# A product-key expert layer: 16 tokens' first projection by gathered rows, 48 tokens' gates by one-hot products, low halves in one subtraction

**Profiler page.** The page is one execution under the profiler, slowest core; times in us unless marked ns, Lnnn a source line. Parts: engine busy times, 40 slices in busy tenths (PEclk is TensorE's granted clock), DMA queues, the critical chain, the costliest instruction groups (busy, mean ns, idle before and its releaser), DMA issues.

```text
span 970.0 us, 18017 instructions
## 1 busy us (share of the span) xinstructions
PE 959.7 (99%) x6807; PEld 918.2 (95%) x6807; DVE 808.9 (83%) x1575; ACT 542.7 (56%) x953; POOL 491.0 (51%) x315
## 2 busy tenths in 40 slices
PE   8999999999999999999999999999999999999997
PEld 8898799999999999999998888889999999999997
DVE  5988776456999999999988787768898899989987
ACT  7775456546555555554465565555555555555556
POOL 1001001001488888888888888827478882333310
PEclk9999999999999999999999999999999999999999
DMA  9699764534537787878778878878999999999992
GB/s 317 217 318 323 255 231 160 188 90 152 194 67 205 165 225 168 214 170 203 204 192 208 193 181 185 204 201 305 331 359 336 339 354 378 351 372 343 391 326 98
DMA packets 134265, 235.61 MB, mean 243 GB/s; under 512 B 38624, under 2 KB 87520, under 8 KB 133824
## 3 DMA queue, kind: packets, MB, share of 16 engines
q1 hardware_dynamic: 97552, 208.66, 64.2%
q0 software_dynamic: 36224, 25.70, 14.3%
q10 hardware_dynamic: 432, 0.57, 0.2%
HBM read 216.38 MB, written 17.97 MB: 242 GB/s over the span
## 4 chain that ended last, share of the span: by engine, by line
PE 54%; POOL 32%; issue 7%; DVE 3%; DMA 2%; ACT 1%; ACTq 0%; POOLq 0%; DVEq 0%
POOL wmap L478 32%; PE acc L1693 11%; PE bank L1693 11%; PE acc L1437 11%; PE bank L1694 5%; PE acc L1694 5%; PE acc L1419 4%; PE acc L1420 2%; PE acc L1423 1%; DVE wsp L891 1%; PE bank L1535 1%; DMA wblk<-wmap 1%; DMA wmap<-gate,widx 1%; PE bank L1390 1%; PE acc L1425 1%
## 5 line engine op out<-in xcount | busy, mean ns | idle before, releaser
L478 POOL DMA_INDIRECT wmap<-gate,widx x192 | 321.0, 1672 | 90.2 <-issue 59.4
L760 ACT ACTIVATE hl<-raw 128x1024 fp32r<-128x1024 f32 x192 | 202.8, 1058 | 86.9 <-PE bank L1659 41.6
L1142 DVE TENSOR_TENSOR hl<-raw,hl 128x1024 fp32r<-128x1024 f32 x99 | 120.9, 1221 | 24.9 <-ACT hl L760 24.6
L501 POOL DMA_INDIRECT vg<-v,idx_v x48 | 79.7, 1659 | 111.8 <-DVE acc_s L1283 90.8
L1626 PE MATMUL bank<-xt,hl 128*128 128x256 f32 x480 | 135.9, 283 | 0.0
L1627 PE MATMUL bank<-xt,hl 128*128 128x256 f32 x480 | 135.7, 283 | 0.0
L1628 PE MATMUL bank<-xt,hl 128*128 128x256 f32 x480 | 135.7, 283 | 0.0
L1149 DVE TENSOR_TENSOR hl<-raw,hl 128x512 fp32r<-128x512 f32 x186 | 119.4, 688 | 16.9 <-ACT hl L760 15.6
L1693 PE MATMUL bank<-whl,hl 128*128 128x416 f32 x380 | 121.0, 368 | 0.7 <-DVE acc L1291 0.7
L1693 PE MATMUL acc<-whl,hl 128*128 128x416 f32 x380 | 121.6, 370 | 0.1
L1658 PE MATMUL bank<-xt,hl 128*128 128x512 f32 x288 | 102.4, 399 | 0.0
(11 more groups left out here) (306 smaller groups left out, 2390.1 us busy)
## 6 DMA issues: line engine op xcount, KB each, us to landing
raw<-u_t SPq DMA_DIRECT2D x128, 512.0 KB, 4.6
raw<-v SPq DMA_DIRECT2D x128, 512.0 KB, 6.1
wmap<-zeros SPq DMA_DIRECT2D x6, 2048.0 KB, 11.6
wblk<-wmap SPq DMA_DIRECT2D x62, 192.0 KB, 6.3
wraw<-w_in SPq DMA_DIRECT2D x9, 1024.0 KB, 9.2
wraw<-w_pq SPq DMA_DIRECT2D x8, 1024.0 KB, 5.3
wraw<-w_ck SPq DMA_DIRECT2D x4, 1024.0 KB, 8.2
wraw<-w_cv SPq DMA_DIRECT2D x4, 1024.0 KB, 6.7
```

The costliest lines, as they stand in the source:

```text
L478: nc.gpsimd.indirect_dma_start(out=wmap, out_offset=bass.IndirectOffsetOnAxis(ap=set_ranks(widx, k)[:, h, r:r + 1], axis=0), in_=set_ranks ...
L760: nc.scalar.activation(eslot(k, 0, second), raw[:, k // 2, k % 2], ACT.Copy).then_inc(ready, 1)
L1142: V.tensor_tensor(eslot(k, 1, second), raw[:, k // 2, k % 2], eslot(k, 0, second).bitcast(F32), ALU.subtract).then_inc(ready, 1)
```

**Starting point.**

| | before |
|---|---|
| time, median of 3 runs | 971.55 us (971.28 to 972.2) |
| profiled execution: its span | 970.0 us |
| TensorE busy | 959.7 us (99%) |
| VectorE busy | 808.9 us (83%) |
| ScalarE busy | 542.7 us (56%) |
| GpSimd busy | 491.0 us (51%) |
| chain that ended last | TensorE 54%, GpSimd 32%, issue 7%, VectorE 3% |
| DMA, mean | 243 GB/s |

**Task.**

```python
def peer_ffn(xn, w_q, sub_keys, u, v):
    ...
    q = (t @ w_q).reshape(T, PEER_HEADS, 2, PEER_HALF)
    s = jnp.einsum('thpd,hpnd->thpn', q, sub_keys).astype(jnp.float32)
    s_top, i_top = lax.top_k(s, PEER_TOPK)
    ...
    best_s, pos = lax.top_k(cand_s, PEER_TOPK)
    ids = jnp.take_along_axis(cand_i, pos, axis=-1).reshape(T, PEER_HEADS * PEER_TOPK)
    gates = jax.nn.softmax(best_s, axis=-1).reshape(T, PEER_HEADS * PEER_TOPK)
    ...
        act = jax.nn.gelu(jnp.einsum('td,ted->te', x_c, u[ids_c]), approximate=False)
        return jnp.einsum('te,ted->td', g_c.astype(x_c.dtype) * act, v[ids_c])
```

**Patch.** The last 16 of the sparse tokens leave the u products, whose matmuls become 240 columns wide (UT) for every key; the form with 512 columns and its wide_sum are gone. Their dot products with u are taken from gathered rows: GpSimd issues 16 gathers of 128 rows each, woven into its last scatters, and VectorE takes each product and sum in one operation (u_dot) against replicated token rows, at keys 92 to 120; the activation dump keeps 32 tokens. Two row buffers serve the gathers. The tokens with one-hot gates grow from 16 to 48, so from 4 groups to 12, now every third key from key 84, with one buffer for the one-hot matrices instead of two; the scattered tokens fall from 192 to 160. The low part of a u key is one subtraction of 1024 columns instead of two of 512.

```diff
+UT = T - NSB
-HT = 64
+HT = 32
-SETS = ((0, 0, 64, 8), (0, 64, 64, 8), (1, 0, 32, 4), (1, 32, 32, 4))
+SETS = ((0, 0, 64, 8), (0, 64, 64, 8), (1, 0, 32, 4))
-HALVES = 0
-WIDE0 = 80
-ROUTE0 = 95
+LATE0 = 76
+ROUTE0 = 84
+RSTEP = 3
+HALVES_TO = 0
+XREP_KEY, DOT0 = 90, 92
+NUG = 2
...
+            def u_rows(c):
+                if c == 0:
+                    pool.wait_ge(s_sbk, 64)
+                    pool.wait_ge(s_xg, 1)
+                if c >= NUG:
+                    pool.wait_ge(s_dot, c - NUG + 1)
+                nc.gpsimd.indirect_dma_start(out=ug[c % NUG][:], out_offset=None, in_=urow,
+                                             in_offset=bass.IndirectOffsetOnAxis(ap=idx_v[:, NDA + c:NDA + c + 1], axis=0)).then_inc(s_ug[c % NUG], 16)
...
+                            if b == len(BATCHES) - 1 and r % 2:
+                                u_rows((nr * (h - h0) + r) // 2)
...
-            def wide_sum(j):
-                dve.wait_ge(s_um, j + 1)
-                if j >= WIDE0 + 2:
-                    dve.wait_ge(s_ua, j - 1)
-                V.tensor_reduce(acc[:, j % 2, 0:T], ubank(j)[:].rearrange("p (a t) -> p t a", a=2), X, ALU.add).then_inc(s_us, 1)
-
-            parts, batches = PARTS0, EARLY
+            def u_dot(c):
+                dve.wait_ge(s_ug[c % NUG], 16 * (c // NUG + 1))
+                row = ug[c % NUG]
+                V.scalar_tensor_tensor(row[:], row[:], 1.0, xrep[:], ALU.mult, ALU.mult,
+                                       accum_out=dots[:, c:c + 1]).then_inc(s_dot, 1)
+
+            parts, batches, dot = PARTS0, EARLY, 0
             for j in range(KEYS):
-                if j >= WIDE0:
-                    wide_sum(j)
-                if HALVES <= j < KEYS - 4:
+                if j < HALVES_TO:
                     split_low_halves(j % 4, s_ul, (s_uh, j + 5))
                 elif j < KEYS - 4:
                     split_low(j % 4, s_ul, (s_uh, j + 5))
...
+                if dot < NDB and j == dot_key(dot):
+                    u_dot(dot)
+                    dot += 1
...
                 for c in range(DC):
-                    pe.matmul(dst, uh[:, c], xt[:, c, 0], start=(c == 0), stop=False)
-                    pe.matmul(dst, uh[:, c], xt[:, c, 1], start=False, stop=False)
-                    last = pe.matmul(dst, ul[:, c], xt[:, c, 0], start=False, stop=(c == DC - 1))
+                    pe.matmul(dst, uh[:, c], xt[:, c, 0, 0:UT], start=(c == 0), stop=False)
+                    pe.matmul(dst, uh[:, c], xt[:, c, 1, 0:UT], start=False, stop=False)
+                    last = pe.matmul(dst, ul[:, c], xt[:, c, 0, 0:UT], start=False, stop=(c == DC - 1))
...
-            def u_key_wide(slot, dst):
...
-            for j in range(WIDE0, KEYS):
+            for j in range(LATE0, KEYS):
                 pe.wait_ge(s_ul, j + 1)
-                if j < WIDE0 + 4:
-                    pe.wait_ge(s_ua, j - 3)
-                else:
-                    pe.wait_ge(s_us, j - WIDE0 - 3)
-                u_key_wide(j % 4, ubank(j)[:])
+                pe.wait_ge(s_ua, j - 3)
+                u_key(j % 4, ubank(j)[:, 0:UT])
```

More of the change, by code:

```diff
@@ L74 @@
 FMA0, NVG = 12, 3
-NZERO = 6
+NZERO = 5
 WBK = 2
 NWB = KEYS // WBK
-SETS = ((0, 0, 64, 8), (0, 64, 64, 8), (1, 0, 32, 4), (1, 32, 32, 4))
+SETS = ((0, 0, 64, 8), (0, 64, 64, 8), (1, 0, 32, 4))
+TILE_SETS = ((0, 1), (2,))
 BATCHES = ((0, 0, 1), (0, 1, 3), (0, 3, 5), (0, 5, PH), (1, 0, 3), (1, 3, PH))
@@ L81, with build @@
 PARTS0 = 14
-HALVES = 0
-WEAVE = 92
-WIDE0 = 80
+WEAVE = 80
+LATE0 = 76
 RUN = 7
 GAINS = 6
-ROUTE0 = 95
-def build(nc, x, mem, par, wa, wx, w, keys_t, u_t, v, wmap, adump, sgate, sidx, xres, out):
+ROUTE0 = 84
[3 more added lines that the diff above has]
+NUG = 2
+def build(nc, x, mem, par, wa, wx, w, keys_t, u_t, urow, v, g_row, wmap, adump, sgate, sidx, xres, xrows, out):
     ctx = ExitStack()
@@ L101, in build @@
         K = 1024
-        act_s = at("act_s", 0, [KEYS, NS])
+        act_s = at("act_s", 0, [KEYS, NSA])
+        xrep = at("xrep", 16 * K, [D])
+        ug0 = at("ug0", 20 * K, [D])
         act_w = at("act_w", 24 * K, [KEYS, DT])
@@ L132, in build @@
         zeros = at("zeros", m + 4 * K, [512])
-        oh_i = at("oh_i", m, [2, GRP, P])
-        oh_j = at("oh_j", m + 4 * K, [2, GRP, P])
+        oh_i = at("oh_i", m, [GRP, P])
+        oh_j = at("oh_j", m + 2 * K, [GRP, P])
+        ug1 = at("ug1", m + 4 * K, [D])
         m += 8 * K
         kt3 = at("kt3", m, [3, OT])
[L137 to L146, removed]
+        gate_s = at("gate_s", m + 576, [NSD])
+        idx_v = at("idx_v", m + 768, [NSD], U32)
+        idx_a = at("idx_a", m + 960, [NDA], U32)
+        late = at("late", m + 1152, [2, OT])
+        aw_s = at("aw_s", m + 1536, [NSD])
+        w_s = at("w_s", m + 1728, [NSD])
+        stage_g = at("stage_g", m + 1920, [PH * TOPK])
+        stage_i = at("stage_i", m + 2432, [PH * TOPK], U32)
+        wblk = at("wblk", m + 1920, [2, WBK, WT])
+        sel = at("sel", m + 4480, [NS])
+        dots = at("dots", m + 4672, [NDB])
         cand = at("cand", m, [256])
@@ L154, in build @@
         dest = at("dest", m + 3 * K + 512, [PH * TOPK])
-        m += 4 * K + 512
-        gate = at("gate", m, [WT]); m += 768
-        widx = at("widx", m, [WT], U32); m += 768
+        m += 4 * K + 640
+        gate = at("gate", m, [WT]); m += 640
+        widx = at("widx", m, [WT], U32); m += 640
         tcol = at("tcol", m, [8]); m += 32
@@ L232, in build @@
         s_fold, s_shift = sem("s_sparse_folded"), sem("s_sparse_shifted")
-        s_us = sem("s_u_halves_added")
         s_stg, s_sst, s_sbk, s_ix = (sem(n) for n in (
             "s_sparse_staged", "s_sparse_stored", "s_sparse_back", "s_sparse_index"))
-        s_ag = [sem(f"s_act_gathered{i}") for i in range(-(-NSD // ACTB))]
+        s_ag = [sem(f"s_act_gathered{i}") for i in range(NDA // ACTB)]
         s_vg = [sem(f"s_v_rows{i}") for i in range(NVG)]
+        s_ug = [sem(f"s_u_rows{i}") for i in range(NUG)]
+        s_xrd, s_xrb, s_dot, s_dg = (sem(n) for n in ("s_x_rows_stored", "s_x_rows_back", "s_u_dot", "s_dot_gelu"))
+        s_xg = sem("s_x_rows_gained")
         s_ysp = sem("s_y_sparse")
@@ L322, in placed, with group_at, dot_key @@
         def placed(j):
-            return GRP * max(0, min(NGRP, (j - ROUTE0) // 2 + 1))
+            return GRP * max(0, min(NGRP, (j - ROUTE0) // RSTEP + 1))
+        def group_at(j):
+            g, rest = divmod(j - ROUTE0, RSTEP)
+            return g if rest == 0 and 0 <= g < NGRP else None
+        def dot_key(c):
+            return DOT0 + 15 * c // 8
+        ug = (ug0, ug1)
         block = ctx.enter_context(nc.Block())
@@ L358, in _ @@
                     sp.dma_start(keys[:], keys_t).then_inc(s_keys, 16)
+            sp.wait_ge(s_xs, 4 * TT)
+            sp.dma_start(xrows, xs[P - NSB:P, 1]).then_inc(s_xrd, 16)
             sp.wait_ge(s_pv, 8 + 4)
@@ L364, in _ @@
             sp.dma_start(xres, flat(xrt[:])).then_inc(s_xd, 16)
-            ad = adump.rearrange("(i j t) o -> i j (t o)", i=KEYS, t=NS)
+            ad = adump.rearrange("(i j t) o -> i j (t o)", i=KEYS, t=NSA)
             def dump(j0, j1):
@@ L379, in _ @@
                                          near[t0:t0 + nt, :].rearrange("t (r c) -> t r c", c=nc_)).then_inc(s_sst, 16)
-                if j == 96:
+                if j == XREP_KEY:
+                    sp.wait_ge(s_rt, TT * PH)
+                    sp.wait_ge(s_xrd, 16)
+                    for r in range(P // NSB):
+                        sp.dma_start(xrep[NSB * r:NSB * r + NSB], xrows).then_inc(s_xrb, 16)
+                    sp.dma_start(ug0[:], g_row.broadcast_to([P, D])).then_inc(s_xrb, 16)
+                if j == 93:
                     sp.wait_ge(s_sst, 64)
@@ L472, in _ @@
                 for h in range(h0, h1):
-                    for k in (2 * t, 2 * t + 1):
+                    for k in TILE_SETS[t]:
                         nr = SETS[k][3]
@@ L480, in _ @@
                                 in_=set_ranks(gate, k)[:, h, r:r + 1], in_offset=None, compute_op=ALU.add).then_inc(s_sca[k], 16)
+                            if b == len(BATCHES) - 1 and r % 2:
+                                u_rows((nr * (h - h0) + r) // 2)
+            for c in range(2 * (BATCHES[-1][2] - BATCHES[-1][1]), NDB):
+                u_rows(c)
             for k, (_, _, _, nr) in enumerate(SETS):
@@ L490, in act_rows @@
             def act_rows(c0, c1):
-                for c in range(c0, min(c1, NSD)):
+                for c in range(c0, min(c1, NDA)):
                     nc.gpsimd.indirect_dma_start(out=aw_s[:, c:c + 1], out_offset=None, in_=adump,
@@ L762, in gelu @@
             def gelu(j):
-                if j < WIDE0:
-                    act.wait_ge(s_um, j + 1)
-                    u = ubank(j)
-                else:
-                    act.wait_ge(s_us, j - WIDE0 + 1)
-                    u = acc[:, j % 2]
+                act.wait_ge(s_um, j + 1)
+                u = ubank(j)
                 n = placed(j)
```

(92 more changed lines are left out.)

**Effect.** Change in run time: +2.5%.

The changed kernel takes 995.25 us (median of 4, 992.7 to 997.43) against 971.51 us for the kernel before: a ratio of 1.0246, 95% interval 1.0227 to 1.0266, so 24 us slower.

A forecast was written before the change was run, and what follows sets the result against it. TensorE was taken to bound all u keys: narrow matmuls save about 17.5 us, one-hot groups add 7.5, net 10 us less, with 4 us allowed for GpSimd's weave. Forecast 965 us, between 954 and 979 us.

The forecast's parts named there:

- Pace of the narrow matmuls: TensorE, all u keys: a 240-column matmul takes some 111 ns, 2.66 us a key, saving about 17.5 us on the path.
- eight more one-hot groups: TensorE in u: 64 more matmul records at the narrow pace add 7.5 us, leaving net 10 us less.
- VectorE nearly level with TensorE late in u: Late u keys: VectorE estimated at 2.9 us a key against TensorE's 2.66 + 0.3.
- The weave of scatters and gathers falls behind the dots: GpSimd: at some 7 us a gather against dots every 5.5 us, it holds up VectorE's low parts; 4 us allowed.
- 18 us at worst: Rival: VectorE waits for each of the first ten gathers, about 18 us together, TensorE starves: 979 us; slower given 0.27.
- The single subtraction saves 0.15 us of VectorE a key: VectorE's low part in u: one subtraction of 1220 ns replaces two of 687, 0.15 us less a key.

**Why the prediction was wrong.**

The main cause of the measured 24 us: VectorE takes the first dot product in its program order at key 92, and the gather that feeds it stood in GpSimd's program behind a backlog of scatters. The dot was reached at 542 us, the gather went out at 565.3 us, VectorE stood 27.3 us, and TensorE, which needs the low parts and one-hot rows that VectorE computes behind the dot, stood 28.2 us. Leaving out gathers and dots gave 960.17 us, 35.1 us less than the changed kernel and 11.6 us less than the kernel before; with the gathers alone issued earlier, the first of them 12 scatters sooner, the kernel took 975.33 us.

- *Pace of the narrow matmuls: 111 ns, worth 17.5 us, less 7.5 us for eight more one-hot groups.* Right. 110.5 ns were measured, and with gathers and dots left out the rest of the change gained 11.6 us where 10 were forecast. The 7.5 us were a little high: they price 64 records at the old pace of 117.6 ns, and the eight records of one group took 0.81 us (541.31 to 542.12 us), which makes 6.5 us for eight groups.
- *VectorE nearly level with TensorE late in u.* Too careful. With gathers and dots left out it was busy 12 to 13 of 20 us in two late stretches at TensorE's full pace; sixteen dots of 1.22 us are 20 us over some 80 us more. It was short of rows, not of time.
- *The weave of scatters and gathers falls behind the dots; 4 us allowed, 18 us at worst.* This is the step that failed. That VectorE waits for rows in program order and TensorE starves behind it was right, and with the gathers issued earlier the weave could be seen by itself: 6.6 us a gather against 5.5 us a dot, and 12.0 us of waits on TensorE (ten steps of 7 against 5.5 us, as forecast, would make 15 us rather than the 18 allowed at worst). But the estimate let the weave start on time. It priced the steps between gathers and put the queue ahead of the first one at nothing; that queue sent the first gather out 23 us after VectorE had come to the first dot, and with 4.2 us more until the rows were there VectorE stood 27.3 us. The trace of the kernel before had a full queue in sight: from 300 us until its last scatter at 634 us GpSimd's scatters stood about 0.3 us apart. Two things lengthened it: the pauses for a head's scatters to land were 8.7 us ahead of the first gather, and GpSimd began the second half of the tokens at 530.4 us, against 516.0 us with the low parts in two operations again.
- *The single subtraction saves 0.15 us of VectorE a key.* The saving was half of that, and its other side was missed. Two operations in a row overlap, 1.29 us for a pair of 687 ns each; with the single subtraction alone in the kernel before, VectorE's busy time fell from 808.9 to 800.2 us, 0.07 us for each of 124 keys. A scatter of GpSimd takes longer beside VectorE's subtractions, and longer still when they are longer: from 340 to 500 us, where VectorE chooses experts, a scatter took 1.69 us in the mean and 2.07 at most with operations of 512 columns, 1.90 and 2.64 us with 1024 (1.72 and 2.01 with the 512 put back). The Trainium skill, page "SBUF — State Buffer", section "Who interferes with whom", has this rule: a `tensor_tensor` with both inputs in SBUF contends with GpSimd's reads, and the ports that they share are an exclusive lock. By that rule a longer operation means a longer hold, and the trace agrees: in the kernel before with the single operation a scatter that started 0.12 us into a subtraction of 1.23 us took 2.52 us, and 1.55 us once VectorE stood idle. With two operations put back, the changed kernel took 985.86 us, 9.4 us less; in the kernel before the single operation alone costs 42 us.

In the changed kernel the cost of the single subtraction shows as lateness for the gathers. With 32 fewer scatters the last one starts at 617.7 us, early enough for v: VectorE waits 1.2 us for gate blocks there, against 45.2 us in the kernel before with the single operation. The smaller number of scatters thus hides most of that cost, and the costs of the parts don't add.

With the gathers issued earlier the kernel was still 15.2 us above the one without gathers and dots. TensorE's five waits for one-hot rows, behind ten short waits of VectorE at the dots, are 12.0 us of that, and 2.9 us are busy time of TensorE (949.3 against 946.4 us). What stays open is whether a wider spacing of the dots would remove them; it was not tried.

**What to carry to other kernels.**

When work is appended to the program of an engine that is off the critical path, ask when that engine gets to it, not only how long it takes: a busy share of 85% with no gaps but those of issue is a queue, and an in-order consumer on another engine can inherit its length (the gather was 23 us late here). An operation that slows GpSimd is priced by what GpSimd then finishes late: in the kernel before, two operations of 512 columns instead of one of 1024 cost VectorE 0.07 us a key more, and the kernel is 42 us faster with them. And when a consumer in program order waits, look at what else stands behind it there: TensorE does not need the dots there, and stopped for the low part (done at 571.9 us) and the one-hot rows (578.5 us) behind the first one.

**What the runs showed of the hardware.**

GpSimd's scatters and VectorE's subtractions can fall into step: in the kernel before with the single subtraction a scatter and the gap behind it take 1.86 us when VectorE is idle, and a u key takes 2.83 us. From 601 to 609 us every scatter began 0.12 or 0.13 us after a subtraction did and ran 2.52 us, one for each key, and scatters of this length ran on until VectorE stopped at 644.7 us. The 192 scatters took 428 us from first to last start (255.6 to 683.4) instead of 379 us (255.4 to 634.3). Which of a scatter's accesses is held up no run here shows.

The idle time had a small second price. TensorE's granted clock was 1.00 until the hole, 0.87 in the stretch in which the hole begins (540 to 560 us), 0.50 (1.2 GHz of 2.4) in the stretch in which TensorE worked 1.41 of 20 us, and 0.95 and 0.91 in the two stretches after. TensorE's busy time was 950.3 us with the hole and 946.4 us in the run without gathers, so about 4 us.
